# Decoder block on 8 cores: the last two expert gathers taken as whole rows, and one more eighth of w_ple_gate loaded behind the gathers

## The chip, the cores and the metric

One Trainium2 chip; the kernel runs as one program on its 8 NeuronCores, each with its own slice of 32 tokens and no traffic between the cores. The metric is the device time of one execution on the slowest core, in microseconds, lower is better. All data is float32.

## What is computed

One layer of a decoder on 256 tokens of width 1024: two attention branches, gated and merged into `h`, then a layer of retrieved experts (PEER), a gated per-layer embedding (PLE) and a layer norm. The part that matters here is the second half:

```python
q = (ht @ w_q).reshape(T, PEER_HEADS, 2, PEER_KEY_DIM // 2)
s_half = jnp.einsum('thpd,hpnd->thpn', q, sub_keys)
top_s, top_i = lax.top_k(s_half, PEER_TOPK)
...
best_s, best_pos = lax.top_k(cand_s, PEER_TOPK)
experts = jnp.take_along_axis(cand_i, best_pos, axis=-1)
gates = jax.nn.softmax(best_s, axis=-1)
...
a = jnp.einsum('td,ted->te', xc, u_tab[ec])
w = gc * jax.nn.gelu(a, approximate=False)
peer = jnp.einsum('te,ted->td', w, v_tab[ec])
...
r = ALPHA * h + peer
ple = jax.nn.sigmoid(r @ w_ple_gate + b_ple_gate) * (p @ w_ple_proj)
x = layer_norm(r + ple, ln2_g, ln2_b)
```

Each token picks 8 heads x 16 experts of 16,384. Every expert has a row of 1024 numbers in `u_tab` and one in `v_tab`.

## The kernel before

The host lays `u_tab` and `v_tab` side by side as one table `uv` of 16,384 rows of 2048 numbers (8 KB a row: the u half, then the v half). A core has 32 tokens and 8 heads, and lays them on 128 partitions as 4 groups of heads x 32 tokens, so one gather of 128 rows (1 MB) brings one expert for each of the 128 (token, head) pairs of a pass. There are `GATHERS` = 32 of them (2 heads for each partition x 16 experts), and eight buffers `uv0` to `uv7` (`SLOTS`).

**The queues.** SP's program (function under `block.sync`) issues all weight loads in a fixed order and ends with the first `PLE_EARLY` eighths of `w_ple_gate` (512 KB each), issued when `mix_full` says that the buffers they overwrite are free. Then it only waits for the output. POOL's program (under `block.gpsimd`) issues the gathers in order, each through `indirect_dma_start` (the helper `gather`, L336), behind a wait on `experts_ready` (the indices; from VectorE in three pieces) and on `values_done` (the buffer is free again: TensorE has consumed gather g-8). Behind the gathers it issues the other eighths of `w_ple_gate` (L362) and four quarters of `w_ple_proj` (256 KB each, L364), which have no wait of their own.

**What a gather feeds.** VectorE multiplies the u half by the repeated `h` and sums along the row (L930): one number per partition. ScalarE takes its gelu (L704), VectorE spreads gelu times gate over a 128x32 diagonal `w_diag` (L920), and TensorE multiplies that by the v half, accumulating over all 32 gathers in bank 7 (L574). The end of that matmul is `values_done`.

**The last two gathers.** `LATE` = 2: gathers 30 and 31 are each split in two of half the row. The table is viewed as 32,768 half rows; VectorE makes the half-row numbers from the expert numbers with three small operations (L899, L902, L903), and POOL issues, in this order, u of 30, u of 31, v of 30, v of 31 (L336 with the index `half_row`). The v halves have semaphores of their own (`v_in`), on which TensorE waits ahead of the last two matmuls.

**The end.** When bank 7 is complete, VectorE forms `r` (L937), TensorE turns it (L390), and multiplies it by the eight eighths of `w_ple_gate` in order, each behind the wait on its load (`quartered`, L384, wait in `arrived`). Behind that on TensorE stand the four pieces of `p @ w_ple_proj` (L590), again each behind its load. The sigmoid (L710), the product and sum in two halves (L946, L948) and the layer norm (L951 to L961) close the kernel.

Of the kernel before, what the change touches and what calls it, by code (L numbers as in the profile page):

```python
# [21 lines left out]
P = 128  # L22
D = 1024
# [17 lines left out]
PH, NK, DKH, TK = 8, 128, 128, 16  # L41
# [4 lines left out]
EXPERTS = NK * NK  # L46
GATHERS = PH * TK // Q
SLOTS = 8
LATE = 2
EXPERTS_FROM = (0, TK // 2, TK)  # L50
PLE_EARLY = 3
WE = 4
HALVES = 2
HC = DQ // HALVES
# [10 lines left out]
U32 = mybir.dt.uint32  # L65
ALU = mybir.AluOpType
# [37 lines left out]
def memory(nc):  # L104

    m = {}
    base = -(-nc.sbuf_base // 32) * 32

    def put(name, shape, off, dt=F32):
        m[name] = nc.alloc_sbuf_tensor_at(name, shape, dt, offset=base + off)  # L110
        return off + -(-int(np.prod(shape[1:])) * 4 // 32) * 32


    a, b, c, d = 0, 32 * KB, 64 * KB, 84 * KB
# [48 lines left out]
    r = put("pq", [P, HQ, DKH], keys)  # L163
    r = put("pqT", [P, HQ, P], r)
    r = put("sims2", [P, HQ, NK], r)
    r = put("topv", [P, HQ, TK], r)
    r = put("topi", [P, HQ, TK], r, U32)
    r = put("topf", [P, HQ, TK], r)
    r = put("cand", [P, 2, TK * TK], r)
    r = put("cand2", [P, 2, TK * TK], r)  # L170
    r = put("best", [P, 2, TK], r)
    r = put("bpos", [P, 2, TK], r, U32)
    r = put("bab", [P, 2, 2, TK], r, U32)
    r = put("babf", [P, 2, 2, TK], r)
    r = put("eq", [P, 2, 2 * TK, TK], r)
    r = put("key", [P, 2, 2, TK], r)
    r = put("expert", [P, 2 * TK], r, U32)
    r = put("expert_last", [P, LATE], r)
    r = put("half_row", [P, 2, LATE], r, U32)
    r = put("ex", [P, 2, TK], r)  # L180
    r = put("gates", [P, 2 * TK], r)
    r = put("act", [P, GATHERS], r)
    r = put("act_gelu", [P, GATHERS], r)
    r = put("w_diag", [P, WE, TC], r)
# [52 lines left out]
    "ckv_root cq_root std_ready std2_ready centred bias2_ready gate_exp gelu_ready ple_sig rT_even rT_odd "  # L237
    "zeroed steps_made consts_made ckv_ready k_roped q_roped ckvT_ready cqT_ready qm_roped nmax_ready gate_biased y_ready merged_ready "
    "mean_part var_part h_ready experts_ready gate_in dot_ready diag_ready r_ready mean2_part var2_part out_ready "
    "late_experts_ready out_written values_done dve_step").split()  # L240


def rope(nc, dve, dv, src, dst, tmp, table, heads, rot, done):
# [15 lines left out]
def program(nc, io):  # L259
    m = memory(nc)  # L260
# [14 lines left out]
    with ExitStack() as ctx:  # L275
        ps = [ctx.enter_context(nc.psum_tensor(f"bank{b}", [P, 512], F32)) for b in range(8)]
        s = {n: ctx.enter_context(nc.semaphore(n)) for n in SIGNALS}
        loaded = {n: [ctx.enter_context(nc.semaphore(f"{n}_piece{i}_in")) for i in range(count)] for n, count in PIECES.items()}
        v_in = [ctx.enter_context(nc.semaphore(f"late_v{i}_in")) for i in range(LATE)]
        uv_in = [ctx.enter_context(nc.semaphore(f"uv_slot{i}_in")) for i in range(SLOTS)]  # L280
        block = ctx.enter_context(nc.Block())

# [50 lines left out]
        @block.gpsimd  # L333
        def _(pool):
            def gather(dst, table, index, arrived):
                pool.indirect_dma_start(out=dst, out_offset=None, in_=table, in_offset=bass.IndirectOffsetOnAxis(ap=index, axis=0)  # L336
                                        ).then_inc(arrived, 16)


            nc.gpsimd.iota(m["steps"][:], pattern=[[-1, P]], base=0, channel_multiplier=1)  # L340
            nc.gpsimd.iota(m["count"][:], pattern=[[1, TK]], base=0, channel_multiplier=0).then_inc(s["steps_made"], 1)

            for g in range(GATHERS - LATE):
                if g in EXPERTS_FROM:
                    pool.wait_ge(s["experts_ready"], EXPERTS_FROM.index(g) + 1)
                if g >= SLOTS:
                    pool.wait_ge(s["values_done"], g - SLOTS + 1)
                else:
                    pool.wait_ge(s["pq_full"], g // (SLOTS // 2) + 1)
                gather(m[f"uv{g % SLOTS}"][:], io["uv"], m["expert"][:, g:g + 1], uv_in[g % SLOTS])  # L350

            halves = io["uv"].rearrange("e (w d) -> (e w) d", w=2)
            pool.wait_ge(s["late_experts_ready"], 1)
            for w in range(2):
                for i in range(LATE):
                    g = GATHERS - LATE + i
                    pool.wait_ge(s["values_done"], g - SLOTS + 1)
                    gather(m[f"uv{g % SLOTS}"][:, w * D:(w + 1) * D], halves, m["half_row"][:, w, i:i + 1],
                           (uv_in[g % SLOTS], v_in[i])[w])

            for k in range(PLE_EARLY, KD):
                pool.dma_start(m["w_ple_gate"][:, k], io["w_ple_gate"][:, k]).then_inc(loaded["w_ple_gate"][k], 16)  # L362
            for k in range(HALVES * KP):
                pool.dma_start(m["w_ple_proj"][:, k], io["w_ple_proj"][:, k]).then_inc(loaded["w_ple_proj"][k], 16)  # L364

        @block.tensor
        def _(pe):
# [28 lines left out]
            for k in range(KD):  # L396
                if k % (KD // PIECES["head"]) == 0:
                    pe.wait_ge(loaded["head"][k // (KD // PIECES["head"])], 16)
                for n in range(NT):
                    last = nc.tensor.matmul(ps[n][:, 0:CKR], m["xT"][:, k, n * P:(n + 1) * P], m["w_ckv"][:, k, :],  # L400
                                            start=(k == 0), stop=(k == KD - 1))
# [10 lines left out]
            for k in range(KD):  # L412
                c, i = divmod(k, KQ)
                last = nc.tensor.matmul(tile(7, c, i * P, (i + 1) * P), own(k), ident, start=True, stop=True)
# [3 lines left out]
            for k in range(KK):  # L418
                for n in range(NT):
                    last = turn(0, (k * NT + n) * P, m["ckv"][:, n, k * P:(k + 1) * P])  # L420
            last.then_inc(s["ckvT_full"], 1)
            for n in range(NT):
                last = turn(1, n * P, m["ckv"][:, n, KVLORA:CKR], ROPE)
# [6 lines left out]
            for n in range(NT):  # L430
                pe.wait_ge(s["k_roped"], n + 1)
                for c in range(KW):
                    last = turn(2 + n, c * P, m["k"][:, n, c * P:(c + 1) * P])
# [89 lines left out]
            for i in range(KQ):  # L523
                last = turn(6, i * P, m["z"][:, i * P:(i + 1) * P])
# [43 lines left out]

            for g in range(GATHERS):
                pe.wait_ge(s["diag_ready"], g + 1)  # L570
                if g >= GATHERS - LATE:
                    pe.wait_ge(v_in[g - GATHERS + LATE], 16)
                for c in range(Q):
                    last = nc.tensor.matmul(tile(7, c, 0, DQ), m["w_diag"][:, g % WE, :],  # L574
                                            m[f"uv{g % SLOTS}"][:, D + c * DQ:D + (c + 1) * DQ],
                                            start=(g == 0), stop=(g == GATHERS - 1))
                last.then_inc(s["values_done"], 1)
# [144 lines left out]
        def _(dve):  # L722
# [148 lines left out]
            for e in range(2):  # L871
# [22 lines left out]
                else:  # L894
                    top16([(cand, cand2, best, bpos)])
                    name_experts(e, 0, TK)

            last = slice(TK - LATE, TK)
            dv.done(nc.vector.scalar_tensor_tensor(out=m["expert_last"][:], in0=m["key"][:, 1, 0, last], scalar=float(NK),  # L899
                                                   in1=m["key"][:, 1, 1, last], op0=ALU.mult, op1=ALU.add))  # L900
            dv.wait(dve)
            dv.done(nc.vector.tensor_scalar(m["half_row"][:, 0, :], m["expert_last"][:], 2.0, None, ALU.mult))  # L902
            nc.vector.tensor_scalar(m["half_row"][:, 1, :], m["expert_last"][:], 2.0, 1.0, ALU.mult,  # L903
                                    ALU.add).then_inc(s["late_experts_ready"], 1)

            nc.vector.tensor_scalar(nbest, m["best"][:, :, 0], -1.0, None, ALU.mult).then_inc(s["gate_in"], 1)
            dve.wait_ge(s["gate_exp"], 1)
            dv.done(nc.vector.reciprocal(inverse, total))
# [152 lines left out]
```

## Time and profile before

| | |
|---|---|
| time, median of 3 runs (lowest to highest) | 247.41 us (247.13 to 247.49) |
| the profiled execution's own time | 246.68 us |
| its span on the slowest core (core 2) | 244.6 us |
| spans of the eight cores | 243.8, 244.0, 244.6, 243.8, 244.5, 243.8, 243.8, 244.0 us |
| busy share on core 2: TensorE, VectorE, ScalarE, GpSimd | 59%, 37%, 17%, 20% |
| moved by DMA on core 2 | 78.72 MB, mean 322 GB/s |
| packets of the two large DMA queues | q1 (SP's loads): 4472, 41.30 MB; q0 (POOL's gathers and loads): 5936, 37.23 MB |

The profile is one execution, read on its slowest core unless a row says otherwise. Times in a row are microseconds from the start of the span. The "DMA" share is the mean busy share of the core's 16 DMA engines, 1.00 being all of them busy all the time. The time outside the span, 246.68 less 244.6, is 2.1 us.

### The profile page before, as it was taken

What the parts mean: (1) busy time and instruction counts of PE and PEld (TensorE: products, weight loads), DVE (VectorE), ACT (ScalarE), POOL (GpSimd) and SP (SyncE); (2) the same over time, 40 slices, a digit from 0 to 9 for tenths busy, and PEclk for the clock granted to TensorE, in tenths of its full rate; (3) what the DMA queues carried; (4) which work ended last, traced back from release to release, by engine and by line L of the source; (5) the groups of instructions that cost most, each with busy time, mean ns of one, the idle gap of its engine ahead of it and who ended that gap; (6) DMA issues with size and microseconds to landing.
All of it is one profiled execution on the core that took longest, in us unless ns stands there. A gap on an engine that the chain in (4) does not pass through costs nothing.

```text
span 244.6 us, 3056 instructions; the slowest of 8 cores (243.8 to 244.6 us)
## 1 busy us (share of the span) xinstructions
PE 145.1 (59%) x1253; PEld 67.2 (27%) x1253; DVE 90.0 (37%) x267; ACT 41.4 (17%) x111; POOL 48.0 (20%) x49
## 2 busy tenths in 40 slices
PE   0699999998999557577561054433333433332583
PEld 0473448544747322334230010100000000000132
DVE  3003105000032201301948894555555555556204
ACT  2006003201237403102030310000000000000322
POOL 0000000000000000000074037444555435920000
PEclk9998899999999875977955555555555555555586
DMA  7999999999999999999999999999999999999970
GB/s 178 267 334 340 327 340 324 356 348 338 346 324 347 328 344 344 339 343 343 328 333 320 332 339 347 340 331 342 342 346 348 336 335 342 331 321 289 372 263 25
DMA packets 10421, 78.72 MB, mean 322 GB/s; under 512 B 1188, under 2 KB 1316, under 8 KB 3108
## 3 DMA queue, kind: packets, MB, share of 16 engines
q1 hardware_dynamic: 4472, 41.30, 50.5%
q0 software_dynamic: 5936, 37.23, 45.0%
q8 instruction: 10, 0.16, 0.3%
q14 instruction: 3, 0.02, 0.0%
HBM read 78.39 MB, written 0.13 MB: 321 GB/s over the span
## 4 chain that ended last, share of the span: by engine, by line
DMA 52%; PE 31%; POOL 6%; DVE 4%; issue 4%; POOLq 1%; ACT 1%; SPq 1%; another core or an unknown queue 0%; DVEq 0%; ACTq 0%
DMA uv<-uv_dram,expert 26%; DMA pwq<-pwq_dram 13%; PE bank L374 12%; DMA w_ple_proj<-w_ple_proj_dram 10%; PE bank L384 6%; POOL uv L336 4%; PE bank L400 4%; DMA head<-head_dram 3%; PE bank L406 1%; PE bank L454 1%; PE bank L462 1%; PE bank L574 1%; PE bank L390 1%; POOL w_ple_gate L362 1%; POOLq L275 1%
## 5 line engine op out<-in xcount | busy, mean ns | idle before, releaser
L574 PE MATMUL bank<-uv,w_diag 128*32 128x256 f32 x256 | 34.4, 633 | 66.7 <-DVE w_diag L920 63.4
L336 POOL DMA_INDIRECT uv<-uv_dram,expert x30 | 37.1, 1238 | 162.7 <-DVE expert L866 121.1
L930 DVE SCALAR_TENSOR_TENSOR uv<-uv,h_rep 128x1024 f32<-128x1024 f32 x32 | 39.1, 1225 | 29.1 <-DMA uv<-uv_dram,expert 28.9
L574 PEld LDWEIGHTS bank<-uv,w_diag 128*32 128x32 f32 x256 | 6.7, 141 | 94.4 <-DVE w_diag L920 89.1
L704 ACT ACTIVATE act_gelu<-act 128x1 f32<-128x1 f32 x32 | 6.5, 203 | 80.0 <-DVE uv L930 80.0
L920 DVE TENSOR_SCALAR w_diag<-made,act_gelu,gates 128x32 f32<-128x32 f32 x32 | 13.3, 417 | 6.6 <-ACT act_gelu L704 6.5
L374 PE MATMUL bank<-w_k,head 128*128 128x512 f32 x32 | 15.7, 654 | 0.0
L384 PE MATMUL bank<-pwq,hT 128*32 128x256 f32 x128 | 11.4, 502 | 6.6 <-DMA pwq<-pwq_dram 6.4
L400 PE MATMUL bank<-head 128*128 128x288 f32 x32 | 10.1, 483 | 8.0 <-DMA head<-head_dram 8.0
L374 PE MATMUL bank<-w_v,head 128*128 128x512 f32 x32 | 13.9, 592 | 0.0
L400 PEld LDWEIGHTS bank<-head 128*128 128x128 f32 x32 | 7.3, 232 | 10.3 <-DMA head<-head_dram 8.0
L384 PE MATMUL bank<-w_br,yT 128*32 128x256 f32 x64 | 6.3, 564 | 5.2 <-DMA w_br<-w_br_dram 5.2
L374 PEld LDWEIGHTS bank<-w_k,head 128*128 128x128 f32 x32 | 6.6, 208 | 9.0 <-issue 9.0
L374 PEld LDWEIGHTS bank<-w_v,head 128*128 128x128 f32 x32 | 6.0, 190 | 7.2 <-issue 7.2
L384 PE MATMUL bank<-w_gate,head 128*32 128x256 f32 x128 | 7.6, 380 | 0.6 <-DMA w_gate<-w_gate_dram 0.6
L384 PEld LDWEIGHTS bank<-pwq,hT 128*32 128x32 f32 x128 | 4.4, 131 | 12.6 <-DMA pwq<-pwq_dram 8.9
L781 DVE RECIPROCAL small<-small 128x1 f32<-128x1 f32 x1 | 0.2, 164 | 20.8 <-ACT small L657 20.8
L759 DVE TENSOR_SCALAR mask<-bank,head 128x256 f32<-128x256 f32 x1 | 0.5, 484 | 19.4 <-ACT rows L608 19.4
L835 DVE MAX8 topv<-bank 128x8 f32<-128x128 f32 x4 | 1.0, 290 | 16.2 <-PE bank L559 16.2
L336 POOL DMA_INDIRECT uv<-uv_dram,half_row x4 | 5.5, 1368 | 4.0 <-PE bank L574 3.7
L384 PEld LDWEIGHTS bank<-w_gate,head 128*32 128x32 f32 x128 | 4.8, 110 | 3.2 <-issue 1.6
L250 DVE TENSOR_TENSOR rope_tmp<-k,head 128x64 f32<-128x64 f32 x4 | 0.7, 221 | 12.9 <-ACT k L608 12.9
(221 smaller groups left out, 167.0 us busy)
## 6 DMA issues: line engine op xcount, KB each, us to landing
w_gate<-w_gate_dram SPq DMA_DIRECT2D x2, 4096.0 KB, 39.4
pwq<-pwq_dram SPq DMA_DIRECT2D x8, 1024.0 KB, 26.4
w_out<-w_out_dram SPq DMA_DIRECT2D x4, 1024.0 KB, 29.1
w_br<-w_br_dram SPq DMA_DIRECT2D x2, 2048.0 KB, 28.9
w_ple_gate<-w_ple_gate_dram POOLq DMA_DIRECT2D x5, 512.0 KB, 21.6
w_k<-w_k_dram SPq DMA_DIRECT2D x2, 1024.0 KB, 14.9
w_q<-w_q_dram SPq DMA_DIRECT2D x1, 2048.0 KB, 21.6
w_cq<-w_cq_dram SPq DMA_DIRECT2D x1, 2048.0 KB, 27.4
```

The costliest lines, as they stand in the source:

```text
L275: with ExitStack() as ctx:
L336: pool.indirect_dma_start(out=dst, out_offset=None, in_=table, in_offset=bass.IndirectOffsetOnAxis(ap=index, axis=0)).then_inc(arrived, 16)
L362: pool.dma_start(m["w_ple_gate"][:, k], io["w_ple_gate"][:, k]).then_inc(loaded["w_ple_gate"][k], 16)
L374: last = nc.tensor.matmul(ps[bank + n][:, 0:cols], m["xT"][:, k, n * P:(n + 1) * P], m[name][:, k, :], start=(k == 0), stop=(k == KD - 1))
L384: last = nc.tensor.matmul(tile(bank, c, at, at + cols), stationary(k), m[name][:, begin + k, c * cols:(c + 1) * cols], start=(first and k ...
L390: return nc.tensor.transpose(ps[bank][0:width, at:at + P], x, ident)
L400: last = nc.tensor.matmul(ps[n][:, 0:CKR], m["xT"][:, k, n * P:(n + 1) * P], m["w_ckv"][:, k, :], start=(k == 0), stop=(k == KD - 1))
L406: nc.tensor.matmul(ps[4 + i][:, :], m["rows4"][:, R_SEL:R_SEL + P], m["rows4"][:, i * 512:(i + 1) * 512], start=True, stop=True).then_inc( ...
L574: last = nc.tensor.matmul(tile(7, c, 0, DQ), m["w_diag"][:, g % WE, :], m[f"uv{g % SLOTS}"][:, D + c * DQ:D + (c + 1) * DQ], start=(g == 0 ...
L704: nc.scalar.activation(m["act_gelu"][:, g:g + 1], m["act"][:, g:g + 1], ACT.Gelu).then_inc(s["gelu_ready"], 1)
L920: nc.vector.tensor_scalar(m["w_diag"][:, g % WE, :], tok, m["act_gelu"][:, g:g + 1], m["gates"][:, g:g + 1], ALU.mult, ALU.mult).then_inc( ...
L930: nc.vector.scalar_tensor_tensor(out=u, in0=u, scalar=1.0, in1=m["h_rep"][:], op0=ALU.mult, op1=ALU.mult, accum_out=m["act"][:, g:g + 1]). ...
```

## The change

All 32 gathers go through the one loop and take whole rows. What the split of the last two needed goes with it: the half-row table, the three VectorE operations, the two extra gathers and the two semaphores with TensorE's waits on them. `PLE_EARLY` goes from 3 to 2: SP issues two eighths of `w_ple_gate`, POOL six.

```diff
-LATE = 2
 EXPERTS_FROM = (0, TK // 2, TK)
-PLE_EARLY = 3
+PLE_EARLY = 2
...
-            for g in range(GATHERS - LATE):
+            for g in range(GATHERS):
                 if g in EXPERTS_FROM:
                     pool.wait_ge(s["experts_ready"], EXPERTS_FROM.index(g) + 1)
...
                 gather(m[f"uv{g % SLOTS}"][:], io["uv"], m["expert"][:, g:g + 1], uv_in[g % SLOTS])
-
-            halves = io["uv"].rearrange("e (w d) -> (e w) d", w=2)
-            pool.wait_ge(s["late_experts_ready"], 1)
-            for w in range(2):
-                for i in range(LATE):
-                    g = GATHERS - LATE + i
-                    pool.wait_ge(s["values_done"], g - SLOTS + 1)
-                    gather(m[f"uv{g % SLOTS}"][:, w * D:(w + 1) * D], halves, m["half_row"][:, w, i:i + 1],
-                           (uv_in[g % SLOTS], v_in[i])[w])
 
             for k in range(PLE_EARLY, KD):
                 pool.dma_start(m["w_ple_gate"][:, k], io["w_ple_gate"][:, k]).then_inc(loaded["w_ple_gate"][k], 16)
...
                 pe.wait_ge(s["diag_ready"], g + 1)
-                if g >= GATHERS - LATE:
-                    pe.wait_ge(v_in[g - GATHERS + LATE], 16)
...
-            last = slice(TK - LATE, TK)
-            dv.done(nc.vector.scalar_tensor_tensor(out=m["expert_last"][:], in0=m["key"][:, 1, 0, last], scalar=float(NK),
-                                                   in1=m["key"][:, 1, 1, last], op0=ALU.mult, op1=ALU.add))
-            dv.wait(dve)
-            dv.done(nc.vector.tensor_scalar(m["half_row"][:, 0, :], m["expert_last"][:], 2.0, None, ALU.mult))
-            nc.vector.tensor_scalar(m["half_row"][:, 1, :], m["expert_last"][:], 2.0, 1.0, ALU.mult,
-                                    ALU.add).then_inc(s["late_experts_ready"], 1)
```

On POOL, at the end of its program (gathers 28 to 31 and the loads behind them; `uv_68` to `uv_71` are the buffers of slots 4 to 7), before:

```order
L336 DMA uv_68<-uv_dram,expert 128x2048
L336 DMA uv_69<-uv_dram,expert 128x2048
L336 DMA uv_70<-uv_dram,half_row 128x1024
L336 DMA uv_71<-uv_dram,half_row 128x1024
L336 DMA uv_70<-uv_dram,half_row 128x1024
L336 DMA uv_71<-uv_dram,half_row 128x1024
L362 DMA w_ple_gate<-w_ple_gate_dram 128x1024 x5
L364 DMA w_ple_proj<-w_ple_proj_dram 128x512 x4
```

and in the changed kernel:

```order
L332 DMA uv_68<-uv_dram,expert 128x2048
L332 DMA uv_69<-uv_dram,expert 128x2048
L332 DMA uv_70<-uv_dram,expert 128x2048
L332 DMA uv_71<-uv_dram,expert 128x2048
L349 DMA w_ple_gate<-w_ple_gate_dram 128x1024 x6
L351 DMA w_ple_proj<-w_ple_proj_dram 128x512 x4
```

Four half gathers became two whole ones, and six eighths of `w_ple_gate` stand behind them in place of five. On SP, the end of the list of loads (`pwq_56` and `pwq_52` are the two halves of the PEER query weights), before:

```order
L303 DMA pwq_56<-pwq_dram 128x2048 x4
L303 DMA pwq_52<-pwq_dram 128x2048 x4
L303 DMA w_ple_gate<-w_ple_gate_dram 128x1024 x3
L330 DMA out_dram<-y_out 128x256
```

and in the changed kernel:

```order
L299 DMA pwq_56<-pwq_dram 128x2048 x4
L299 DMA pwq_52<-pwq_dram 128x2048 x4
L299 DMA w_ple_gate<-w_ple_gate_dram 128x1024 x2
L326 DMA out_dram<-y_out 128x256
```

SP's list is one load shorter; nothing else in it moved.

## Rows read from the trace of the kernel before

**Rows 1.** The page, 40 slices of the span: granted clock, DMA share, rate

```profile
PEclk9998899999999875977955555555555555555586
DMA  7999999999999999999999999999999999999970
GB/s 178 267 334 340 327 340 324 356 348 338 346 324 347 328 344 344 339 343 343 328 333 320 332 339 347 340 331 342 342 346 348 336 335 342 331 321 289 372 263 25
```

**Rows 2.** Chain that ended last, core 2: start us, us, what

```profile
131.15 21.86 DMA uv<-uv_dram,expert
...
214.77 24.39 DMA w_ple_proj<-w_ple_proj_dram
239.16 0.04 issue
239.21 0.47 PE bank L590 x8
```

**Rows 3.** Timeline of POOL, core 2: gathers 0, 8, first half gather, loads behind

```profile
122.24 1.13 POOL L336 DMA_INDIRECT uv<-uv_dram,expert  x1 [121.07 <-DVE expert L866]
...
144.33 1.35 POOL L336 DMA_INDIRECT uv<-uv_dram,expert  x1 [12.24 <-PE bank L574]
...
202.99 1.39 POOL L336 DMA_INDIRECT uv<-uv_dram,half_row  x1 [1.94 <-PE bank L574]
...
208.96 1.56 POOL L336 DMA_INDIRECT uv<-uv_dram,half_row  x1 [0.31 <-PE bank L574]
210.53 2.71 POOL L362 DMA_DIRECT2D w_ple_gate<-w_ple_gate_dram  x5
```

**Rows 4.** Timeline of VectorE, core 2: dots of gathers 23, 28 and 29

```profile
202.34 1.23 DVE L930 SCALAR_TENSOR_TENSOR uv<-uv,h_rep 128x1024 f32<-128x1024 f32 x1 [1.29 <-DMA uv<-uv_dram,expert]
...
217.81 1.22 DVE L930 SCALAR_TENSOR_TENSOR uv<-uv,h_rep 128x1024 f32<-128x1024 f32 x1 [1.26 <-DMA uv<-uv_dram,expert]
...
221.76 1.22 DVE L930 SCALAR_TENSOR_TENSOR uv<-uv,h_rep 128x1024 f32<-128x1024 f32 x1 [2.15 <-DMA uv<-uv_dram,expert]
```

**Rows 5.** Timeline of TensorE and its weight loads, core 2: gather 28, 31, and the end

```profile
219.66 1.08 PE L574 MATMUL bank<-uv,w_diag 128*32 128x256 f32 x8 [1.98 <-DVE w_diag L920]
...
229.13 1.08 PE L574 MATMUL bank<-uv,w_diag 128*32 128x256 f32 x8 [0.86 <-DMA uv<-uv_dram,half_row]
...
231.87 4.88 PE L384 MATMUL bank<-w_ple_gate,rT 128*32 128x256 f32 x64 [0.43 <-ACT rT L608]
...
236.11 0.16 PEld L384 LDWEIGHTS bank<-w_ple_gate,rT 128*32 128x32 f32 x8 [0.45 <-DMA w_ple_gate<-w_ple_gate_dram]
```

**Rows 6.** Windows of all cores (cores 2 and 4): busy of engines, PEclk, DMA share, GB/s

```profile
core 2: us, PE busy (x) PEld busy (x) DVE busy (x) ACT busy (x) POOL busy (x), PEclk, DMA share, GB/s
206.00:214.00 8.00, 2.69 (x24) 0.60 (x24) 4.45 (x9) 0.61 (x3) 7.38 (x10) 0.50 0.97 337
218.00:226.00 8.00, 2.16 (x16) 0.41 (x16) 4.92 (x10) 0.61 (x3) 0.00 (x0) 0.50 0.98 290
226.00:234.00 8.00, 4.98 (x39) 1.92 (x43) 1.72 (x5) 1.97 (x4) 0.00 (x0) 0.50 1.01 362
...
core 4: us, PE busy (x) PEld busy (x) DVE busy (x) ACT busy (x) POOL busy (x), PEclk, DMA share, GB/s
...
218.00:226.00 8.00, 2.81 (x24) 0.40 (x16) 4.40 (x9) 0.61 (x3) 0.00 (x0) 0.50 0.99 316
```

**Rows 7.** Timeline of core 4: dot of gather 28, values of gather 31

```profile
219.29 1.23 DVE L930 SCALAR_TENSOR_TENSOR uv<-uv,h_rep 128x1024 f32<-128x1024 f32 x1 [1.78 <-DMA uv<-uv_dram,expert]
...
228.70 1.08 PE L574 MATMUL bank<-uv,w_diag 128*32 128x256 f32 x8 [0.16 <-DMA uv<-uv_dram,half_row]
```

**Rows 8.** DMA queues of core 2, 124.8 to 130 us: packets, MB, share

```profile
q0 software_dynamic: 163, 1.24, 78.2%
q1 hardware_dynamic: 141, 0.48, 24.2%
```

**Rows 9.** DMA queues of core 1, 124.4 to 130 us

```profile
q1 hardware_dynamic: 106, 0.36, 17.6%
```

**Rows 10.** Windows of core 2, end of the loads: columns as in rows 6

```profile
236.00:238.00 2.00, 1.22 (x24) 0.36 (x23) 0.00 (x0) 1.16 (x2) 0.00 (x0) 1.00 0.54 217
238.00:240.00 2.00, 1.61 (x28) 0.87 (x28) 0.88 (x4) 1.11 (x4) 0.00 (x0) 1.00 0.05 18
```

**Rows 11.** Timeline of core 0: dot of gather 28, values of 31, and the end

```profile
217.94 1.23 DVE L930 SCALAR_TENSOR_TENSOR uv<-uv,h_rep 128x1024 f32<-128x1024 f32 x1 [1.46 <-DMA uv<-uv_dram,expert]
...
228.33 1.08 PE L574 MATMUL bank<-uv,w_diag 128*32 128x256 f32 x8 [0.78 <-DMA uv<-uv_dram,half_row]
...
231.06 6.16 PE L384 MATMUL bank<-w_ple_gate,rT 128*32 128x256 f32 x64 [0.43 <-ACT rT L608]
237.04 0.96 PE L590 MATMUL bank<-w_ple_proj,head 128*32 128x128 f32 x24
...
238.21 0.43 PE L590 MATMUL bank<-w_ple_proj,head 128*32 128x128 f32 x8 [0.21 <-DMA w_ple_proj<-w_ple_proj_dram]
```

More of the change, by code:

```diff
@@ L177, in memory @@
     r = put("expert", [P, 2 * TK], r, U32)
-    r = put("expert_last", [P, LATE], r)
-    r = put("half_row", [P, 2, LATE], r, U32)
     r = put("ex", [P, 2, TK], r)
@@ L239 @@
     "mean_part var_part h_ready experts_ready gate_in dot_ready diag_ready r_ready mean2_part var2_part out_ready "
-    "late_experts_ready out_written values_done dve_step").split()
+    "out_written values_done dve_step").split()
 def rope(nc, dve, dv, src, dst, tmp, table, heads, rot, done):
@@ L278, in program @@
         loaded = {n: [ctx.enter_context(nc.semaphore(f"{n}_piece{i}_in")) for i in range(count)] for n, count in PIECES.items()}
-        v_in = [ctx.enter_context(nc.semaphore(f"late_v{i}_in")) for i in range(LATE)]
         uv_in = [ctx.enter_context(nc.semaphore(f"uv_slot{i}_in")) for i in range(SLOTS)]
```

## The prediction

> **What bounds the kernel now.** I began with the 40 slices [rows 1]: from the second slice to the 39th the 16 DMA engines are busy at 0.9 or more of the time, at about 340 GB/s, whatever the compute engines do. TensorE runs at 0.5 of its clock (1.2 GHz) through nearly all the gathers and nobody minds. The chain [rows 2] says the same at the end: the last quarter of w_ple_proj, issued at 214.77, lands at 239.16, and the eight matmuls that wait for it begin at 239.21. So the kernel ends when its DMA list ends, plus 5.4 us (244.6 less 239.2) of layer norm and store that the change doesn't touch. The question for each part is then: does it add DMA time, take some away, or leave an engine of the 16 idle. Three places matter: where SP's loads end and the gathers begin (about 125 us), the last gathers (218 to 229 us), and the compute from the last gather to the first w_ple_proj matmul, which must stay shorter than the loads beside it.
>
> **Term 1, half rows become whole rows.** The bytes are the same, 2 MB. In whole rows a gather lands every 3.09 us on core 2: the dots of gathers 23 and 28, each released by its own gather, start at 202.34 and 217.81, five gathers apart [rows 4]. Gathers 29 to 31 should then have landed 9.28 us after 28. The v half of 31 in fact lands at 229.1 [rows 5], 11.3 us after: 2.0 us more. Part of this is visible already on gather 29, which is whole but comes 3.95 us after 28 [rows 4], as if slowed by the half rows beside it. Core 0 needs 10.39 us (217.94 to 228.33) [rows 11], 1.1 too many; core 4 9.41 (219.29 to 228.70) [rows 7], 0.1 too many. The rates agree: 337 GB/s at 206 to 214 us, 290 on core 2 and 316 on core 4 at 218 to 226 us, where the halves run, with the engines as busy as ever (0.97 to 0.99) [rows 6]. 47 GB/s less for 8 us is 0.38 MB or 1.1 us of transfer on core 2; 21 less is 0.5 us on core 4. So each half-row packet occupies its engine for longer than half of a whole one. The saving is between 0.1 and 2.0 us. As the slowest core sets the time, and core 4 (244.5) is nearly as slow as core 2 (244.6) with little to save, I take less than the mean of the three (1.1): **-0.8 us**.
>
> The Trainium skill says otherwise: in "DMA: Bandwidth & Descriptors", section Specifications, transfers reach the line rate from 512 B on, so 4 KB rows would be as good as 8 KB ones. By that rule this term is zero; what remains of the sum is +0.2. It is rival A below.
>
> **Term 2, one eighth less ahead of the gathers.** SP's loads cover the time in which the experts are found and the first gather is on its way. The first gather is issued at 122.24 [rows 3] and its first packets are seen from 124.8 on. After that moment core 2 still moves 0.48 MB of SP's queue [rows 8], core 1, counted from its own first gather packets, 0.36 MB [rows 9]. The eighth taken away is 0.52 MB, 1.55 us at 337 GB/s. So on core 2 the queues would run dry for (0.52-0.48)/0.337, 0.1 us, on core 1 for 0.5 us, in the mean over engines. The bounds are 0, since the engine that lags most (SP's queue still has packets when the gathers' queue carries 78% of the stretch [rows 8]) loses nothing, and the whole 1.55 us, if the first gather's packets come later than I think. I take **+0.3 us**. Such a gap is not won back: all that follows is DMA-bound.
>
> **Term 3, the eighth comes back behind the gathers.** From the last v half (229.13) to the last eighth of w_ple_gate (236.11) five eighths land [rows 5], 1.40 us each, against 1.55 at the gathers' rate; the 362 GB/s of 226 to 234 us [rows 6] agree. **-0.1 us**, between -0.15 and 0 (if the eighth was as fast on SP's queue).
>
> At the very end the DMA share is 0.54, then 0.05 [rows 10], about one engine of 16: one engine lags and ends the list alone. The Trainium skill, same page, section Latency and other measured facts, says that two of the engines are usually the slow ones, and guesses that POOL-issued DMAs are the cause; by it the eighth would be dearer on POOL's queue, and this term no gain. The rows of five eighths above already are landings of the last engine.
>
> **Edits that cost nothing.** Three VectorE operations between the expert names and the gate (some 0.35 us) go, so the first dot is earlier; but gather 8 is issued at 144.33 [rows 3] and the first eight gathers keep the engines busy until 153.0 (131.15 + 21.86) [rows 2], so even with the 1.55 us less ahead of them the queue doesn't run dry. POOL issues two gathers less, and its loads behind them some 3 us earlier (the last half gather is issued at 208.96, the whole one that replaces it can go where the second u half went, near 206); they wait 20 us in the queue anyway, so issue time is covered. SP's third issue goes, and SP has only the output to wait for. TensorE's two waits on v halves go.
>
> **The compute behind the last gather** gets longer. Now dot and gelu of gather 31 are done while its v half travels, and TensorE starts as it lands. With a whole row, dot, gelu, diagonal come first: from the dot's start to TensorE's start it is 1.85 us for gather 28 (217.81 to 219.66) [rows 4, 5]. But the gather also lands one eighth (1.40 to 1.55 us) earlier relative to the end of the list. On core 2: gather 31 lands at 217.81+9.28-1.55+0.3 = 225.8, TensorE starts at 227.7, w_ple_gate at 230.4 (2.74 us on, 229.13 to 231.87) and ends by 235.3 with its 4.88 us, while the eighth piece lands near 225.8+6x1.40 = 234.2. The last w_ple_proj load comes 10.0 us after the last of five eighths' start now (229.1 to 239.16), 11.4 with six: 237.3. So the DMA list still ends last on core 2. On core 0 w_ple_gate takes 6.16 us [rows 11], at 0.5 of the clock nearly to its end: 230.5+6.2 = 236.7, then 0.96 for three pieces, 237.7, against 238.21 now. Tight, but no new bound.
>
> **Sum.** -0.8+0.3-0.1 = -0.6 us. On the profiled execution 246.68 becomes 246.1; it lies 0.7 below the median of the three runs, so on the median **247.41 becomes 246.8**. A measurement of this kernel can tell about 0.2% (0.5 us) from no change, so this is just over what can be seen.
>
> **Rivals.**
> A. *The half rows were not the cause of the dip* (a dip of the memory at that time, or work that the slow engine would lose anyway). For it: core 4's 9.41 us, the page's rule. Against: the rate falls on both cores of [rows 6] just there, on the others by less or as much. Then +0.2, 247.6: no change.
> B. *The cover runs out.* Place: the 16 engines at 123 to 126 us. If the first gather's packets can't start before what we see and the lagging engines don't matter, the gap comes near the whole 1.55; with term 1 at 0.8 and term 3 at 0.1 the change is slower from a gap of 0.9 us on. Price at the bound +0.65: 248.1. For it: core 1 is at 0.5 already by bytes alone, and an engine idle while another lags isn't seen in a sum of bytes. Against: 0.48 MB still queued on the slowest core.
> C. *The tail becomes compute.* TensorE's clock rises in the middle of w_ple_gate on core 2 and only at its end on core 0. With TensorE idle for longer between the last two gathers it may not rise at all: w_ple_gate 6.2 us and w_ple_proj at twice 0.96/24 each, 2.6 us: on core 0 230.5+6.2+2.6 = 239.3; on core 4, whose gather 28 is 1.35 us later [rows 7, 11], 240.6, against 239.6 on the slowest core now. +1.0: 248.4. Against: all that starts before is 0.6 us earlier than now.
> That the change doesn't do what it says is excluded by the order of the queues, shown above.
>
> **Chances.** The forecast's mechanism 0.54, of which 0.09 comes out under the 0.5 us that can be told; A 0.20; B 0.17; C 0.09. Faster by over 0.2%: 0.45; within 0.2%: 0.29; slower by over 0.2%: 0.26. The forecast's own range is 245.4 (2.0 saved, no gap, -0.15) to 247.5. The full range reaches over A and B to 248.2; beyond it lie C and a gap with nothing saved.
>
> **What would show it.** In the changed profile: gathers 29 to 31 landing 3.1 us apart and no dip under 330 GB/s before the last lands (term 1; else A); DMA share at 122 to 127 us still over 0.9, a gap of half a microsecond at most, and the first dots that wait for a gather up to 1.5 us earlier than now (term 2; else B); TensorE waiting for w_ple_gate's last eighth and for every w_ple_proj piece as now (else C). The prediction is wrong if the last w_ple_proj load lands later than 239.2 us from the span's start on the slowest core.

## The result, and the profile after

| | kernel before | changed kernel |
|---|---|---|
| median of 42 runs each | 247.50 us | 248.37 us |
| ratio, 95% interval | | 1.0034 (1.0021 to 1.0047) |
| spans of the cores in the profiled run | 243.8 to 244.6 us | 242.5, 245.8, 246.4, 244.6, 243.9, 244.4, 243.8, 245.1 us |

The change makes the kernel 0.8 us slower, and the interval leaves out no change. The forecast was 0.6 us faster, and 248.37 lies above its range (to 248.2).

The 40 slices of the changed kernel's page:

```profile
PEclk9997999999999778975965555555555555555577
DMA  6999999999999999999989999999999999999960
GB/s 176 279 336 321 335 343 344 364 340 351 327 295 344 342 333 348 338 336 350 311 273 310 339 335 325 339 346 338 350 342 348 334 347 346 336 334 312 342 245 25
```

The 21st slice (123 to 129 us) moves 273 GB/s, where before [rows 1] it moved 333. The windows of the slowest core, 2, show why (columns as in rows 6: the last two are the DMA share and GB/s):

```profile
122.00:123.00 1.00, 0.00 (x0) 0.00 (x0) 0.93 (x3) 0.00 (x0) 0.00 (x0) 1.00 0.89 324
123.00:124.00 1.00, 0.00 (x0) 0.00 (x0) 0.93 (x5) 0.00 (x0) 0.48 (x1) 1.00 0.89 340
124.00:125.00 1.00, 0.00 (x0) 0.00 (x0) 0.90 (x6) 0.00 (x0) 0.70 (x2) 0.72 0.61 242
125.00:126.00 1.00, 0.95 (x12) 0.49 (x16) 0.93 (x3) 0.00 (x0) 0.92 (x1) 0.50 0.91 172
126.00:127.00 1.00, 0.98 (x12) 0.10 (x4) 0.66 (x3) 0.00 (x0) 0.78 (x1) 0.50 0.60 188
127.00:128.00 1.00, 0.51 (x2) 0.29 (x2) 0.00 (x0) 0.38 (x1) 0.69 (x2) 0.50 1.02 369
```

From 124 to 127 us the engines move 0.60 MB, where 337 GB/s would have been 1.01 MB: 1.2 us of transfer is lost, and 0.9 us of it shows as idle time. Note the row of 125 to 126 us: 0.91 busy, but 172 GB/s. Engines are held then by packets that bring few bytes. On this core the first gather was issued at 123.5 (timeline of POOL), against 122.2 in the trace before [rows 3]:

```profile
123.52 1.14 POOL L332 DMA_INDIRECT uv<-uv_dram,expert  x1 [122.35 <-DVE expert L851]
```

So the full rate is back 3.5 us after the first gather was issued. Over the eight cores the first gather goes out between 120.6 and 123.5, and the late ones run dry the longest. In the trace before, the cores were spread much the same, from 120.6 to 122.9.

The dots of gathers 28 to 31 on the same core (timeline of VectorE):

```profile
218.31 1.22 DVE L907 SCALAR_TENSOR_TENSOR uv<-uv,h_rep 128x1024 f32<-128x1024 f32 x1 [1.11 <-DMA uv<-uv_dram,expert]
222.70 1.22 DVE L907 SCALAR_TENSOR_TENSOR uv<-uv,h_rep 128x1024 f32<-128x1024 f32 x1 [2.59 <-DMA uv<-uv_dram,expert]
226.50 1.22 DVE L907 SCALAR_TENSOR_TENSOR uv<-uv,h_rep 128x1024 f32<-128x1024 f32 x1 [2.00 <-DMA uv<-uv_dram,expert]
229.37 1.22 DVE L907 SCALAR_TENSOR_TENSOR uv<-uv,h_rep 128x1024 f32<-128x1024 f32 x1 [1.07 <-DMA uv<-uv_dram,expert]
```

All three are whole rows now, and still take 11.06 us from the dot of gather 28 to that of 31, nearly the 11.3 of the half rows [rows 4, 5]. Over the eight cores it is 10.3 us in the mean, against 10.1 to the last v half before; a later trace of the same changed kernel has 9.7. The end on core 2 (timeline of TensorE):

```profile
231.23 1.08 PE L559 MATMUL bank<-uv,w_diag 128*32 128x256 f32 x8 [1.79 <-DVE w_diag L897]
...
233.98 5.25 PE L371 MATMUL bank<-w_ple_gate,rT 128*32 128x256 f32 x64 [0.43 <-ACT rT L593]
239.19 0.43 PE L575 MATMUL bank<-w_ple_proj,head 128*32 128x128 f32 x8
...
241.11 0.43 PE L575 MATMUL bank<-w_ple_proj,head 128*32 128x128 f32 x8 [0.20 <-DMA w_ple_proj<-w_ple_proj_dram]
```

The end still waits for the last w_ple_proj load, now at 241.1, 1.9 us later than the 239.2 of before [rows 2]. That is the sign that the prediction named for being wrong. TensorE reaches w_ple_proj with nothing to wait for at the first piece: compute and loads end close together.

### The profile page after: what moved, and what is told of

It reads as the page before. It is cut to its first block, busy times and chain, and to the rows that moved or that the text cites. A ratio compares the mean times of both kernels' runs of the same rounds, so it can differ in the third digit from the quotient of the medians.

```text
span 246.4 us, 3048 instructions; the slowest of 8 cores (242.5 to 246.4 us)
## 1 busy us (share of the span) xinstructions
PE 145.5 (59%) x1253; PEld 67.1 (27%) x1253; DVE 89.5 (36%) x264; ACT 41.3 (17%) x111; POOL 48.0 (19%) x48
## 4 chain that ended last, share of the span: by engine, by line
DMA 52%; PE 31%; POOL 5%; DVE 5%; issue 4%; POOLq 1%; SPq 1%; ACT 0%; another core or an unknown queue 0%; DVEq 0%
DMA uv<-uv_dram,expert 25%; DMA pwq<-pwq_dram 13%; PE bank L361 12%; DMA w_ple_proj<-w_ple_proj_dram 11%; PE bank L371 6%; PE bank L387 4%; POOL uv L332 3%; DMA head<-head_dram 3%; PE bank L393 1%; PE bank L441 1%; PE bank L449 1%; PE bank L559 1%; PE bank L377 1%; POOL w_ple_gate L349 1%; POOLq L272 1%
## 5 line engine op out<-in xcount | busy, mean ns | idle before, releaser
L332 POOL DMA_INDIRECT uv<-uv_dram,expert x32 | 42.1, 1315 | 165.2 <-DVE expert L851 122.3
L371 PE MATMUL bank<-w_br,yT 128*32 128x256 f32 x64 | 6.8, 600 | 4.8 <-DMA w_br<-w_br_dram 4.8
L371 PE MATMUL bank<-w_ple_gate,rT 128*32 128x256 f32 x64 | 5.3, 495 | 0.4 <-ACT rT L593 0.4
```

The lines of the kernel that those rows point to most:

```text
L371: last = nc.tensor.matmul(tile(bank, c, at, at + cols), stationary(k), m[name][:, begin + k, c * cols:(c + 1) * cols], start=(first and k ...
```

## The experiments

Three theories stood against each other. **C**: less cover, the engines run dry before the first gather. **H**: whole rows lengthen the compute behind the last gather. **Q**: bytes are dearer on POOL's queue behind the gathers. Each result is the ratio to the kernel before, timed beside it on the same chip, with its 95% interval; the microseconds are that ratio less 1, times the median of before there (246.6 to 250.0 us). The chips differ from one group of runs to the next, so a difference between two results carries the intervals of both, some 0.5 us each. The 0.52 MB of the fillers and of an eighth are the same amount. I also read, from windows of one microsecond between 118 and 130 us on each core, the idle time (1 less the DMA share), as a mean over the eight cores: 0.12 us in the kernel before, 0.29 in the changed one. On the slowest core it is 0.1 us before and 1.0 in the changed one.

**Each part alone.** First the load count, with half rows kept:

```diff
-PLE_EARLY = 3
+PLE_EARLY = 2
```

> The kernel before with PLE_EARLY alone changed to 2 (half rows stay). Theory C (cover: the engines idle around 124 us because SP's loads end too soon): +0.5 to +0.9 us over the kernel before, the whole loss of the change, with the DMA share under 0.9 in some microsecond from 123 to 127 us. Rival H (the whole rows cost it, because the last dot, gelu and diagonal now stand behind the last landing): 0 within 0.2 us. Rival Q (an eighth is dearer on POOL's queue than on SP's): +0.8 us, but with the DMA share near 1 at 123 to 127 us.

Measured: 1.0071 (1.0044 to 1.0097), +1.75 us. That is more than the whole change loses, and more than any of the three theories gave. Mean idle time is 0.76 us; on core 4, the slowest, whose first gather is issued last (123.3), it is 1.8 us (windows, columns as above):

```profile
123.00:124.00 1.00, 0.37 (x8) 0.28 (x12) 0.93 (x4) 0.00 (x0) 0.74 (x1) 1.00 0.57 201
124.00:125.00 1.00, 0.70 (x16) 0.13 (x5) 0.90 (x5) 0.23 (x1) 0.70 (x2) 1.00 0.21 86
125.00:126.00 1.00, 0.44 (x2) 0.20 (x2) 0.93 (x3) 0.47 (x3) 0.69 (x2) 1.00 1.00 123
126.00:127.00 1.00, 0.88 (x24) 0.59 (x24) 0.44 (x2) 0.98 (x3) 0.90 (x1) 1.00 0.42 139
```

The DMA queues of that core from 125 to 126 us (packets, MB, share of 16 engines) show what holds the engines there, ten packets of the gathers:

```profile
q0 software_dynamic: 10, 0.08, 90.3%
```

Then whole rows alone (the changed kernel with the constant back at 3):

```diff
-PLE_EARLY = 2
+PLE_EARLY = 3
```

> The changed kernel with PLE_EARLY back at 3 (whole rows stay). Theory C: as the kernel before within 0.3 us, or up to 0.5 us faster if half rows cost something. Rival H: +0.8 us, with TensorE no longer waiting for the w_ple_proj pieces at the end. Rival Q: as the kernel before. Gathers 29 to 31 land 10.3 us after gather 28 if the dip isn't the half rows', 9.3 us if it is.

Measured: 1.0057 (1.0036 to 1.0078), +1.4 us; idle time 0.04 us. H gave this sign (+0.8 us, no wait for the last loads); C and Q gave no loss. Gathers 29 to 31 take 9.8 us, between the two expectations. TensorE on core 4, the slowest:

```profile
232.21 1.08 PE L559 MATMUL bank<-uv,w_diag 128*32 128x256 f32 x8 [2.40 <-DVE w_diag L897]
...
234.95 5.79 PE L371 MATMUL bank<-w_ple_gate,rT 128*32 128x256 f32 x64 [0.43 <-ACT rT L593]
240.56 1.06 PE L575 MATMUL bank<-w_ple_proj,head 128*32 128x128 f32 x32
```

The 32 w_ple_proj matmuls run in one piece, with no load to wait for; so on seven of the eight cores, while in the changed kernel all eight wait for the last load. Each part alone costs more than both together (1.75 and 1.4 against 0.8 us, or 1.3 in the repeat below). Fewer bytes ahead bring the last gathers earlier (dot of gather 28 at 217.0 us in the mean of the cores, against 218.8 here) and put more loads beside the compute tail, which is the room that whole rows need.

**A larger dose.** The changed kernel with no eighth ahead:

```diff
-PLE_EARLY = 2
+PLE_EARLY = 0
```

> The changed kernel with PLE_EARLY 0: no eighth ahead of the gathers, a larger dose. Theory C: three eighths of cover, 4.65 us, less the 0.5 to 1 us that was to spare and some 0.4 us because eighths go faster behind the gathers: +3.2 to +4.0 us over the kernel before, with a stretch of 3 us or more of nearly idle DMA engines from 120 to 126 us. Rival Q: three times the loss of the change, +2.5 us, without such a stretch. Rival H: +0.8 us, as the change.

Measured: 1.0199 (1.0175 to 1.0223), +4.9 us, more than any theory gave. Core 6, whose first gather is issued at 122.4, has the longest gap:

```profile
120.00:122.00 2.00, 0.45 (x9) 0.16 (x8) 1.79 (x8) 0.00 (x0) 0.00 (x0) 1.00 0.35 131
122.00:124.00 2.00, 1.28 (x18) 0.46 (x10) 1.86 (x9) 0.57 (x2) 1.27 (x2) 0.91 0.00 0
124.00:126.00 2.00, 1.75 (x24) 0.99 (x24) 1.51 (x5) 1.97 (x3) 1.70 (x2) 0.50 0.28 61
```

The gap is there as C says (mean idle 2.86 us), and it is not the whole loss. Nor does it pick the slowest core here: core 6 has 4.6 us of idle time and a span of 248.7 us, core 5, the slowest, 1.9 and 249.4.

**The eighth on SP's queue, but late.** SP issues the third eighth once gather 23 is consumed:

```diff
             load("w_ple_gate", range(PLE_EARLY))
+            sp.wait_ge(s["values_done"], GATHERS - SLOTS)
+            load("w_ple_gate", range(PLE_EARLY, PLE_EARLY + 1))
...
-            for k in range(PLE_EARLY, KD):
+            for k in range(PLE_EARLY + 1, KD):
```

> The changed kernel with the third eighth of w_ple_gate issued by SP again, but behind the gathers (when TensorE has consumed gather 23, near 202 us). Theory C: the loss stays, +0.6 to +1.0 us over the kernel before. Rival Q: the loss goes, 0 within 0.3 us. Rival H: +0.8 us.

Measured: 1.0088 (1.0054 to 1.0122), +2.2 us. The test misses its aim. SP's own queue is served beside POOL's: the eighth, issued at 205.3 us, lands after 9.2 us, where POOL's loads take 25, so it goes in among the last gathers and delays them. On no core does TensorE wait for the last load; the tail is compute, as with three eighths ahead. It says nothing on Q.

**Fillers.** SP reads one eighth once more, behind its own, into the dead buffer of w_out0. The result isn't used.

```diff
             load("w_ple_gate", range(PLE_EARLY))
+            sp.dma_start(m["w_out0"][:, 0], io["w_ple_gate"][:, 0]).then_inc(loaded["w_out0"][0], 16)
```

In the changed kernel:

> The changed kernel plus a filler: SP reads one eighth of w_ple_gate (0.52 MB) once more, behind its two, into the dead buffer of w_out0, so that the engines have as much ahead of the gathers as in the kernel before, and 0.52 MB more in all. Theory C (the engine that ends the list stood idle for the whole 1.55 us that the eighth would have filled): the filler is free, so the time stays at the changed kernel's, +0.6 to +1.1 us over the kernel before, and the DMA share at 122 to 127 us is near 1 again. Rival Q (no idle time that matters; an eighth is dearer behind the gathers): the filler costs its transfer, +2.2 to +2.6 us.

Measured: 1.0059 (1.0039 to 1.0079), +1.45 us, between the two expectations; idle time back at 0.12 us. On core 1, the slowest (first gather 122.1):

```profile
124.00:125.00 1.00, 0.40 (x6) 0.29 (x2) 0.93 (x3) 0.38 (x1) 0.73 (x2) 0.81 0.96 320
125.00:126.00 1.00, 0.53 (x6) 0.18 (x8) 0.25 (x2) 0.61 (x2) 0.73 (x2) 0.50 0.88 287
126.00:127.00 1.00, 1.00 (x20) 0.81 (x20) 0.00 (x0) 0.98 (x2) 0.89 (x1) 0.50 1.03 311
```

In the kernel before:

> The kernel before plus the same filler: 0.52 MB where, by theory C, no engine that matters is idle. Theory C: +1.3 to +1.7 us over the kernel before (1.55 us of transfer). If the kernel before still has idle time at 124 us on the core that ends last, less: under +1.0. Rival Q: +1.55 as well, so this is the price of the bytes against which the run with the filler in the changed kernel is read.

Measured: 1.0063 (1.0040 to 1.0086), +1.55 us. So 0.52 MB cost 1.55 us where nothing is idle, and 0.2 to 0.6 us in the changed kernel (1.0059 against 1.0052 or 1.0034, its two results): by these medians 0.9 to 1.4 us were idle time that counted. The intervals of the three results widen that by some 0.5 us either way.

**One gather in halves** (LATE = 1), three eighths ahead:

```diff
-LATE = 2
+LATE = 1
```

> The kernel before with LATE = 1: only gather 31 in halves, three eighths ahead. If half rows cost 0.8 us of DMA time for two gathers (the difference between whole and half rows at two eighths ahead) and one half-row gather is enough to keep the tail short: -0.2 to -0.4 us. If TensorE's tail is already at its limit with one gather less in halves: 0 to +0.4 us, and TensorE no longer waits for the last w_ple_proj load.

Measured: 0.9976 (0.9961 to 0.9991), -0.6 us, with TensorE waiting for the last load on all cores. Repeated later, on another chip:

> One gather in halves, three eighths ahead, once more and on another chip: -0.3 to -0.9 us against the kernel before if its first result (0.9976) holds; within 0.2 us if that was chance.

Measured: 1.0007 (0.9989 to 1.0025). The gain did not come again, so this kernel is not shown to beat the one before.

**More cover than before**, half rows:

```diff
-PLE_EARLY = 3
+PLE_EARLY = 4
```

> The kernel before with PLE_EARLY = 4. Theory C: no idle time is left to fill on most cores, so the list ends when it did; the last gather lands 1.5 us later and the tail (w_ple_gate matmuls, then w_ple_proj) becomes compute on some cores: 0 to +0.6 us. Rival Q (each eighth is dearer on POOL's queue): -0.8 us, or 0 where the compute tail takes over. If late cores still run dry with three eighths ahead: -0.2 to -0.5 us.

Measured: 1.0048 (1.0030 to 1.0066), +1.2 us. No idle time to win (0.09 us), and the tail is compute on cores 1 and 4; core 1, where the values of gather 31 start at 230.8, is the slowest with 245.9 us. Three is the best of 2, 3 and 4 with half rows: less loses cover, more loses the room of the tail.

**Cover by other bytes.** Two eighths and, in place of the third, two quarters of w_ple_proj on SP, half rows:

```diff
             load("w_ple_gate", range(PLE_EARLY))
+            load("w_ple_proj", range(2))
...
-            for k in range(HALVES * KP):
+            for k in range(2, HALVES * KP):
```

> Half rows and two eighths ahead of the gathers, as in the run that lost 0.7%, but with two quarters of w_ple_proj (0.52 MB together) loaded by SP behind them, in place of the third eighth; POOL loads six eighths and two quarters. The bytes ahead of and behind the gathers are those of the kernel before. Theory C (what counts is how long SP's bytes cover the start of the gathers): as the kernel before within 0.3 us. Theory that w_ple_gate's order or its third eighth matters in itself: +1.0 us or more.

Measured: 1.0046 (1.0028 to 1.0063), +1.1 us, not the 0 that C alone gave. The cover is closed (idle 0.07 us). What is new is the order at the end; TensorE on core 3, the slowest:

```profile
236.81 0.64 PE L385 MATMUL bank<-w_ple_gate,rT 128*32 128x256 f32 x8 [1.44 <-DMA w_ple_gate<-w_ple_gate_dram]
238.09 0.64 PE L385 MATMUL bank<-w_ple_gate,rT 128*32 128x256 f32 x8 [0.64 <-DMA w_ple_gate<-w_ple_gate_dram]
238.54 1.25 PE L591 MATMUL bank<-w_ple_proj,head 128*32 128x128 f32 x32
```

Now w_ple_gate is what TensorE waits for last, and all of w_ple_proj, the sigmoid and the sums stand behind it. From the last w_ple_proj matmul to the end of the span it is 5.5 us in the mean of the cores, against 5.0 before, where the first half was already summed. That is 0.5 us of the 1.1; where the rest is lost isn't shown, and the run doesn't show what the cover alone is worth.

**One gather in halves and two eighths:**

```diff
-LATE = 2
+LATE = 1
...
-PLE_EARLY = 3
+PLE_EARLY = 2
```

> One gather in half rows and two eighths ahead. Theory C with half rows at 0.4 us a gather: between the two runs with two eighths ahead (+0.84 us whole, +1.75 us with two in halves), about +1.0 us over the kernel before, with TensorE waiting for every w_ple_proj piece. If the good result of one gather in halves does not depend on the cover: -0.3 us or less.

Measured: 1.0024 (1.0009 to 1.0039), +0.6 us, between the two expectations. Core 0, whose first gather is issued last (123.8), has 2.1 us of idle time and the longest span, 245.6 us.

**Is the tail of whole rows with three eighths ahead compute?** 0.52 MB for nothing on POOL's queue between w_ple_gate and w_ple_proj, in the kernel with whole rows and three eighths:

```diff
+            pool.dma_start(m["w_out0"][:, 0], io["w_ple_gate"][:, 0]).then_inc(filler, 16)
             for k in range(HALVES * KP):
```

> Whole rows and three eighths ahead (the run that lost 0.57% with no wait for the last loads), plus 0.52 MB loaded for nothing by POOL between w_ple_gate and w_ple_proj. If TensorE's tail and not the DMA list ends that kernel: at most +0.5 us over it, so +1.4 to +1.9 us over the kernel before. If the DMA list ends it: +1.45 us over it, +2.8 us or more over the kernel before.

Measured: 1.0071 (1.0051 to 1.0091), +1.75 us, 0.35 us more than without. The loads had room there; compute ended that kernel.

**Nothing behind the gathers but w_ple_proj:**

```diff
-PLE_EARLY = 2
+PLE_EARLY = 8
```

> Whole rows, all eight eighths ahead of the gathers, so that only w_ple_proj (1 MB) stands behind them. Read for the landings of gathers 29 to 31. If they land late (10.3 us for three after gather 28 in the changed kernel) because the engines that are ahead go on to other loads: 9.3 to 9.6 us here. If the last gathers are slow whatever follows: 10.3 us. The time: gather 31 lands near 234 us, tail of TensorE behind it, +4 to +6 us over the kernel before.

Measured: 1.0365 (1.0334 to 1.0397), +9 us. Dots of gathers 28 and 31 on core 2:

```profile
225.55 1.23 DVE L907 SCALAR_TENSOR_TENSOR uv<-uv,h_rep 128x1024 f32<-128x1024 f32 x1 [0.81 <-DMA uv<-uv_dram,expert]
...
235.26 1.23 DVE L907 SCALAR_TENSOR_TENSOR uv<-uv,h_rep 128x1024 f32<-128x1024 f32 x1 [1.69 <-DMA uv<-uv_dram,expert]
```

The time is beyond its expectation (+4 to +6). The gathers take 9.7 us there, 9.9 in the mean, between the two expectations. That is no less than with the whole list behind them: the other profiles with whole rows have 9.7 to 10.3 us, while three gathers of the stretch before (20 to 28, in four of the profiles) take 9.2 to 9.4. So the last gathers are slow with little behind them too.

**What half rows cost, read from all profiles.** In the 10 us that begin 2 us before the dot of gather 28, the nine profiles with two gathers in halves move 312 to 321 GB/s (mean of the cores), the eight with whole rows 318 to 332; in the 10 us before that all twenty profiles move 331 to 343. So most of the dip stays with whole rows. The means are 317 and 325 GB/s; 8 GB/s over 10 us is 0.08 MB, an estimate of 0.25 us for the half rows. The landings agree: from the dot of gather 28 to the last v half it is 10.1 us in the mean, to the dot of a whole gather 31 it is 9.9.

**What a byte costs in either place.** The same POOL filler in the kernel before:

> The kernel before plus 0.52 MB loaded for nothing by POOL between w_ple_gate and w_ple_proj. On SP's queue ahead of the gathers the same bytes cost +1.55 us. Theory C alone (a byte costs the same in either place, only idle time tells them apart): +1.4 to +1.6 us here too. Theory Q as a part (bytes behind the gathers on POOL's queue are dearer): +1.9 us or more.

Measured: 1.0109 (1.0075 to 1.0142), +2.7 us. In the profiled execution the slowest core, 0, issued its first gather at 124.7 and had 0.9 us of idle time, so part of that execution's loss is cover. And SP's filler with two eighths and half rows:

> Half rows, two eighths ahead, and the filler of 0.52 MB on SP behind them. It is the kernel before with its SP list as long as ever and one eighth more on POOL's list. Against the same kernel without the filler (+1.75 us): if the engines that matter stood idle for the whole eighth, the filler is free and the time stays at +1.6 to +1.9 us; if the 0.9 us seen in the changed kernel holds, +2.2 to +2.5 us; if nothing was idle, +3.2 us. It should also equal the run with POOL's filler within 0.3 us, being the same bytes in the same places.

Measured: 1.0090 (1.0061 to 1.0120), +2.2 us, 0.5 us over the same kernel without it, and equal to the run before within their intervals, as it should be. The changed kernel beside them:

> The changed kernel once more, on the chip and against the runs of before that the two fillers are compared with: +0.5 to +1.2 us by every theory; what is read is whether the core that ends last is again one with a late first gather and a low DMA share at 123 to 127 us.

Measured: 1.0052 (1.0028 to 1.0077), +1.3 us. Its slowest core, 4 (first gather 122.6), has the DMA share at 0.75 and 0.73:

```profile
122.00:124.00 2.00, 1.16 (x16) 0.45 (x16) 1.84 (x9) 0.00 (x0) 1.14 (x1) 0.81 0.75 256
124.00:126.00 2.00, 1.02 (x13) 0.51 (x13) 1.66 (x5) 1.05 (x3) 1.66 (x2) 0.53 0.73 213
```

Both fillers once more, side by side:

> The kernel before with 0.52 MB more on SP's queue ahead of the gathers, in one call with the next run, since both were measured in different calls. By its first result +1.2 to +1.9 us.

Measured: 1.0060 (1.0041 to 1.0079), +1.5 us.

> The kernel before with the same 0.52 MB on POOL's queue behind w_ple_gate. If bytes behind the gathers are dearer (theory Q as a part): at least 0.5 us over the run before this one, so +2.0 to +2.8 us. If the first result (1.0109) was chance: equal to it within 0.3 us.

Measured: 1.0133 (1.0101 to 1.0166), +3.3 us. The intervals of this pair are apart, those of the first pair (1.0063 and 1.0109) just overlap: the same 0.52 MB cost 1.2 and 1.8 us more behind the gathers on POOL's queue than ahead of them on SP's. The idle time is 0.09 us, so the repeat isn't explained by cover.

**All cores, or the slowest alone?** The time is that of the slowest core. The spans of all cores in all executions tell the two apart. Each row is against the kernel before, with 95% intervals:

| kernel | mean span of the cores, us | slowest core above that mean, us |
|---|---|---|
| half rows, two eighths | +0.9 (0.4) | +0.6 (0.4) |
| whole rows, three eighths | +0.6 (0.2) | +0.6 (0.4) |
| changed kernel, repeat | +0.5 (0.2) | +0.7 (0.5) |
| changed kernel, SP's filler | +1.3 (0.2) | -0.1 (0.3) |
| kernel before, SP's filler, twice | +1.5 (0.2), +1.6 (0.3) | 0.0 (0.4), 0.0 (0.6) |
| kernel before, POOL's filler, twice | +1.9 (0.3), +2.0 (0.3) | +0.4 (0.4), +0.9 (0.7) |

Where SP's list is too short, the loss is on all cores and, about as much again, on the slowest alone; SP's filler takes the second part away. And the price behind the gathers is only 0.3 to 0.4 us higher on the mean core, hardly beyond the noise. The rest of the 1.2 and 1.8 us is a slowest core further behind the others, and time outside the spans.

## Why the prediction was wrong

**Term 2, the cover (+0.3 forecast), is the step that failed.** It was worked out from bytes and from a mean over engines and cores. The fillers put the idle time that counts at 0.9 to 1.4 us, near the bound of 1.55 that stood in the text; on the slowest core it is 1.0 to 2.1 us in the four profiles with two eighths ahead and nothing in place of the third. Two readings misled me. First, core 2's first gather at 122.2 was taken as if it were fixed; by core it was 120.6 to 122.9 already in the trace before, 120.6 to 123.5 in the changed kernel's, and there the slowest core is the one where it came last. The time is the slowest core's, so the cover has to last for the latest core, not the mean. Second, the cover was counted to the first gather packets, and bytes still queued behind them were set against the eighth. The engines are back at full rate only 3.5 us after the first gather's issue, about a microsecond after those packets. That the bytes still queued sat on engines that lag fits this, and isn't shown, as the traces don't part the 16 engines. Rival B named this place and priced it at 248.1 us, at a chance of 0.17.

**Term 3, the eighth behind the gathers (-0.1 forecast), had the wrong sign.** The 1.40 us between landings of eighths is their spacing in the middle of the list. What the kernel's time moves by is 2.7 to 3.3 us for an extra 0.52 MB there, against 1.5 us ahead of the gathers; on the mean core it is 1.9 and 2.0 against 1.5 and 1.6. The Trainium skill, in "DMA: Bandwidth & Descriptors", section Latency and other measured facts, has two engines usually slower and guesses at POOL-issued DMAs. The runs agree with its direction, and I had set it aside; but which engine ends the list can't be seen in these traces, so why those bytes are dearer stays open. The place (behind the gathers) and the queue (POOL's) were moved together in these fillers, and the one run that tried to part them failed.

Terms 2 and 3 together were +0.2 us. With half rows they measure +1.75 (1.1 to 2.4).

**Term 1, whole rows (-0.8 forecast), stood on a reason that fell.** It was read from gathers 29 to 31 landing late and from the dip of the rate. Both are mostly still there with whole rows: the profiles put the half rows' part at about 0.2 us, so A's view of the dip was nearer. The times can be read from the kernels with two eighths ahead: 1.0071 with two gathers in halves against 1.0024 with one and 1.0034 or 1.0052 with none, 0.5 to 1.2 us. The first interval (from 1.0044) is just clear of that of one gather in halves (to 1.0039) and overlaps those of none, and with three eighths ahead one gather less in halves gave -0.6 and then +0.2 us. So a gain of whole rows is likely, and not shown; if it is near 0.8 us, the term met it by luck. The Trainium skill's rule, cited against the term ("DMA: Bandwidth & Descriptors", section Specifications: line rate from 512 B on), is neither borne out nor refuted by these runs. The lower end of the forecast's own range, 247.41-2.0-0.15, is 245.3 and not 245.4; nothing hangs on it.

**The compute behind the last gather** came out as judged for the changed kernel ("Tight, but no new bound"): the last load is still waited for. The times in that paragraph did not: on core 2 it put gather 31's landing at 225.8, and its dot starts at 229.37; with landing and loads both late, the balance held. Without the sixth eighth behind the gathers whole rows end in compute, +1.4 us. The part judged to be no new bound is the one that ties the two edits together.

**Rival C** did not come: TensorE's clock rose from 0.5 within the w_ple_gate matmuls on the slowest core (0.50 up to 237 us, 0.96 in the microsecond after; the matmuls took 5.25 us, against 4.88 before [rows 5]).

**What would show it** worked as a test: the DMA share of 0.61 and 0.60 at 124 and 126 us pointed to B, the spacing of the last gathers to A's view of the dip.

The account, with sizes as measured: +1.75 us for the eighth. Of this about 1 us is idle time (with SP's filler the same kernel loses 0.5 us more, not 1.55), and 0.7 is the dearer place (2.2 with that filler, less its 1.55). POOL's fillers gave 1.2 and 1.8 us for the place, so the sum closes only within the intervals. The difference to the +0.84 of the whole change, -0.9 us, is left for whole rows; no run shows it by itself, and the profiles show 0.2 us of it.

## What to carry to other kernels

Where one list of loads must cover the time until another starts, size it by the latest core and the latest start seen, up to the time when the second list is at full rate, and not by the bytes that a mean leaves over. But don't take a late start as proof of a gap: with SP's filler in the kernel before (the repeat), core 7 issued its first gather last of all, at 124.7, and was the slowest with only 0.1 us of idle time. Price a byte by adding it: a dead load of the same size in the place in question showed what no row of the profile did, how much of the idle time counted and that two places in a list can have different prices. And when two edits each lengthen or shorten the same stretch (here the loads behind the last gather), time all four combinations; none of the single results adds up to the pair.

## What the runs showed of the hardware

- The same 0.52 MB cost 1.5 us of kernel time on SP's queue ahead of the gathers, and 2.7 and 3.3 us on POOL's behind them. On the mean core it was 1.5 and 1.6 against 1.9 and 2.0. Place and queue were not parted.
- A load on SP's queue issued beside a long POOL queue landed in 9.2 us, POOL's own in 25 (third eighth on SP, late; core 2): the queues are served side by side, so a late SP load overtakes the gathers.
- The engines can be fully busy and move little: 123 GB/s at a share of 1.00 from 125 to 126 us (half rows, two eighths; core 4), with ten gather packets of 0.08 MB on the engines for 90% of the time, against 385 GB/s from 127 us on.
- From the issue of the first gather to the full rate it took 3.5 us (changed kernel, core 2), 3.7 (half rows and two eighths, core 4) and 3.6 (no eighth ahead, core 6). In the last, with nothing else queued, no byte moved in the first 2.8 us.
